# Padding, so that weights, tokens and every other buffer that TensorE reads begin at multiples of 512 bytes

**Trace summary.** The page is one execution under the profiler, slowest core; times in us unless marked ns, Lnnn a source line. Parts: engine busy times, 40 slices in busy tenths (PEclk is TensorE's granted clock), DMA queues, the critical chain, the costliest instruction groups (busy, mean ns, idle before and its releaser), DMA issues.

```text
span 2189.1 us, 31792 instructions
## 1 busy us (share of the span) xinstructions
PE 2151.9 (98%) x13336; PEld 1915.5 (88%) x13336; DVE 1543.9 (71%) x1736; ACT 1336.1 (61%) x1580; POOL 42.8 (2%) x44
## 2 busy tenths in 40 slices
PE   7999999999999999999999899999999999999998
PEld 6899989888888888788888799998998999998986
DVE  5565565699889899988999776666554576666554
ACT  4544436587777777777777474574543654755543
POOL 0000000100000000000000000000110000000100
PEclk9999999999999999999999999999999999999999
DMA  8455554499999999999999555644655565535652
GB/s 277 133 194 179 190 171 140 134 356 351 341 341 363 333 359 343 357 333 355 349 357 362 187 178 162 190 135 137 200 193 192 173 188 161 177 135 154 193 193 77
DMA packets 301591, 511.46 MB, mean 234 GB/s; under 512 B 10496, under 2 KB 177536, under 8 KB 301440
## 3 DMA queue, kind: packets, MB, share of 16 engines
q1 hardware_dynamic: 296464, 498.63, 67.3%
q10 hardware_dynamic: 4976, 10.70, 1.4%
HBM read 503.53 MB, written 1.05 MB: 230 GB/s over the span
## 4 chain that ended last, share of the span: by engine, by line
PE 94%; DVE 4%; issue 1%; ACT 1%; DMA 0%; DVEq 0%; ACTq 0%
PE bank L380 28%; PE bank L382 28%; PE bank L381 28%; PE bank L1744 1%; PE bank L407 1%; PE bank L1341 1%; PE bank L1220 1%; PE bank L413 1%; PE bank L1278 1%; PE bank L445 1%; DVE h L543 1%; DVE h L539 1%; DVE stats L532 1%; PE bank L2007 0%; PE bank L1983 0%
## 5 line engine op out<-in xcount | busy, mean ns | idle before, releaser
L360 DVE TENSOR_TENSOR w_low<-raw,w_high 128x1024 fp32r<-128x1024 f32 x938 | 1137.2, 1223 | 442.7 <-ACT w_high L349 422.5
L349 ACT CAST w_high<-raw 128x1024 fp32r<-128x1024 f32 x938 | 978.3, 1050 | 477.4 <-PE bank L382 453.8
L380 PE MATMUL bank<-x_high,w_high 128*128 128x256 f32 x1712 | 484.5, 283 | 0.0
L381 PE MATMUL bank<-x_low,w_high 128*128 128x256 f32 x1712 | 481.0, 281 | 0.0
L382 PE MATMUL bank<-x_high,w_low 128*128 128x256 f32 x1712 | 481.0, 281 | 0.0
L380 PEld LDWEIGHTS bank<-x_high,w_high 128*128 128x128 f32 x1712 | 322.6, 188 | 0.4
L381 PEld LDWEIGHTS bank<-x_low,w_high 128*128 128x128 f32 x1712 | 322.7, 188 | 0.2
L382 PEld LDWEIGHTS bank<-x_high,w_low 128*128 128x128 f32 x1712 | 322.6, 188 | 0.0
L380 PE MATMUL bank<-w_high,x_high 128*128 128x256 f32 (+1 forms) x712 | 239.7, 337 | 0.0
L381 PE MATMUL bank<-w_low,x_high 128*128 128x256 f32 (+1 forms) x712 | 236.6, 332 | 0.0
L382 PE MATMUL bank<-w_high,x_low 128*128 128x256 f32 (+1 forms) x712 | 236.6, 332 | 0.0
(11 more groups left out here) (335 smaller groups left out, 2951.7 us busy)
## 6 DMA issues: line engine op xcount, KB each, us to landing
raw<-in_moe_wd SPq DMA_DIRECT2D x88, 1024.0 KB, 5.3
raw<-in_w_in SPq DMA_DIRECT2D x84, 1024.0 KB, 5.5
raw<-in_moe_wg SPq DMA_DIRECT2D x80, 1024.0 KB, 5.5
raw<-in_moe_wu SPq DMA_DIRECT2D x80, 1024.0 KB, 5.6
raw<-in_w_up SPq DMA_DIRECT2D x32, 1024.0 KB, 5.6
raw<-in_w_down SPq DMA_DIRECT2D x32, 1024.0 KB, 4.9
raw<-in_w_out SPq DMA_DIRECT2D x16, 1024.0 KB, 4.9
raw<-in_ffn_wg SPq DMA_DIRECT2D x11, 1024.0 KB, 5.2
```

Source lines behind the costliest of these rows:

```text
L349: q.copy(high, raw).then_inc(st.cast, 1)
L360: q.tensor_tensor(low, raw, high.bitcast(F32), ALU.subtract).then_inc(st.low_made, 1)
L380: T.matmul(out, stationary[0], moving[0], start=start, stop=False, skip_group_check=True)
L381: T.matmul(out, stationary[0], moving[1], start=False, stop=False, skip_group_check=True)
```

**Starting point.**

| | before |
|---|---|
| time, median of 3 runs | 2189.95 us (2189.89 to 2190.05) |
| profiled execution: time, span | 2190.46 us, 2189.1 us |
| TensorE matmul busy | 2151.9 us, 98% |
| VectorE busy | 1543.9 us, 71% |
| ScalarE busy | 1336.1 us, 61% |
| granted TensorE clock, mean | 0.998 |
| chain that ended last | TensorE 94%, VectorE 4% |
| DMA | 511.46 MB, mean 234 GB/s |

**Reference program.**

```python
def first_block(x, ...):
    h = layer_norm(x, ln_in_g, ln_in_b)
    for layer in range(DEPTH):                      # DEPTH = 2, D_MODEL = 1024, SEQ = 256
        proj = h @ w_in[layer]
        ...                                          # pool_mixer, stick_breaking_attention
        mix = jnp.concatenate([y_pool, y_sb], axis=-1) @ w_out[layer]
        h = layer_norm(DN_ALPHA * h + mix, ln1_g[layer], ln1_b[layer])
        if layer % 2 == 0:
            f = swiglu(h, ffn_wg[i], ffn_wu[i], ffn_wd[i])          # D_FF = 2816
        else:
            f = moe_ffn(h, moe_router[i], moe_wg[i], moe_wu[i], moe_wd[i])   # top 2 of 8, 2816 wide
        h = layer_norm(DN_ALPHA * h + f, ln2_g[layer], ln2_b[layer])
    return h

def second_block(x, ...):
    for l in range(DEPTH):
        z = rms_norm(x, norm1_g[l]) @ w_in[l]
        ...                                          # hgrn2_chunked, dilated_window_attention
        y = (jax.nn.sigmoid(za) * (o_hg @ w_branch_a[l]) + jax.nn.sigmoid(zb) * (o_att @ w_branch_b[l]))
        x = x + y @ w_out[l]
        h2 = rms_norm(x, norm2_g[l])
        x = x + jnp.square(jax.nn.relu(h2 @ w_up[l])) @ w_down[l]
    return rms_norm(x, final_norm_g)
```

**Modification.** Three unused buffers are put among the allocations: 120 floats behind `router` in `Chip`, 56 floats behind the constants of the first block, and 184 floats in the experts' area, where the two small buffers `slot_gate` and `over_gate` also move ahead of the large ones. No instruction is added or removed; only the addresses of the buffers behind these places move.

```diff
+PAD, PAD_FIRST, PAD_MOE = 120, 56, 184
...
         self.router = self.sb("router", KT * E).rearrange("p (k e) -> p k e", k=KT)
+        self.sb("pad", PAD)
         self.router_split = self.sb("router_split", KT * 2 * E, F32R).rearrange("p (k e) -> p k e", k=KT)
...
         self.counts = take("counts", E)
+        self.slot_gate, self.over_gate = take("slot_gate", 4), take("over_gate", TT)
+        take("pad", PAD_MOE)
         self.split = [take(n, TT * D, TT, dt=F32R) for n in ("h_high", "h_low")]
         self.pick = take("pick", TT * 2 * P, TT, dt=F32R)
         self.pickT = [take(f"pickT{i}", TT * P, TT, dt=F32R) for i in range(4)]
-        self.slot_gate, self.over_gate = take("slot_gate", 4), take("over_gate", TT)
...
             const = take("const", A["const_first"].shape[1])
+            take("pad", PAD_FIRST)
```

**Estimate beforehand.** The prediction took TensorE, busy 98% of the span, to bound the kernel, through matmul count times pitch. 23 us less at 512 columns and zero at 256 gave 2190 - 23 = 2167 us, range 2120 to 2200.

**After the run.** New time over old: 0.9963, so close to no change.

| | before | after |
|---|---|---|
| time, median | 2189.95 us (7 runs, 2189.78 to 2190.22) | 2181.8 us (7 runs, 2181.59 to 2182.95) |
| profiled execution's span | 2189.1 us | 2180.6 us |
| TensorE matmul busy | 2151.9 us | 2141.6 us |
| TensorE weight load busy | 1915.5 us | 1927.0 us |
| granted TensorE clock | 0.998 | 0.997 |

The ratio is 0.9963, 95% interval 0.9952 to 0.9975: 8.15 us faster, about a third of the 23 us that were forecast.

What follows compares the result with a forecast made beforehand.

Steps and rivals of the forecast that it cites:

- That one offset for all operands shortens 512 columns: 512-column matmuls with weights moving: equal offsets cost 6 ns less each, 23 us less in all, 19 us in the experts.
- That 256 columns would come out at zero: 256-column matmuls with x or weights moving: counted as zero, between 22 us less and 15 us more.
- two readings: 256-column matmuls: two small penalties that add, 22 us less, or a cost of equal offsets, 15 us more.
- The forecast's strongest rival: Equal offsets make operand reads collide: 256 columns take 283 ns, 512 gain nothing, 2205 us; slower had chance 0.22.
- Where the buffers lie: Operand addresses before the change, by buffer sizes: weights 32 bytes past a multiple of 512, x on one.
- That the loads might not keep up: Expert weight loads: 362 GB/s needed against 353, so part of the 19 us may return as waits.
- A far larger gain, kept as possible: Matmul pitch: possible if most of the 28 to 48 extra periods came from the offsets; no separate chance given.

**Why the prediction was wrong in size.**

**What the outcome comes from.** TensorE sets the end (busy 98% of the span, before and after), and the start-to-start distance of its matmuls depends on how far apart the moving and the still operands begin, counted modulo 256 bytes. The padding gave weights, tokens and activations the same offset. That took 20.8 us from the 3816 matmuls of 512 columns that did not have it yet, and added 11.9 us to the 6624 of 256 columns with x, and the span fell by 8.5 us, the time by 8.15. With x (the tokens as `x_high` and `x_low`) alone put 32 bytes off again, 9.4 us of the first came back, and 256 columns became 18.3 us cheaper, more than the padding had cost them: 2173.2 us. The 2181.8 us lie inside the forecast range of 2120 to 2200, but the gain was 8.15 us where 23 were forecast.

**That one offset for all operands shortens 512 columns: right.** The prediction took it from one form, mlp_hid, that had equal offsets already and was 6 ns shorter. It stayed at 227 ns from start to start, and the other forms, with medians of 231 to 236 ns before, now have 226 to 227 ns too. The term was 23 us for 3816 matmuls and measured 20.8, which is 5.5 ns each.

**That 256 columns would come out at zero: wrong, and this is the step that failed.** The prediction named two readings, 22 us less (two small penalties that add) or 15 us more (equal offsets cost something), and took the middle. The second was true: +8.3 us with x moving and +3.6 us with weights moving, 11.9 in all. It could have been had from the rows: the 256-column form att_o_att, with equal offsets before the change, stood at 283 ns, and 281 and 279 became exactly that. The same inference that was trusted at 512 columns was not trusted at 256. With it the sum would have been 2190 - 23 + 15 = 2182 us; measured were 2181.8. That it would have come so close is partly luck, as both terms are too large, 23 for 20.8 and 15 for 11.9. The forecast's strongest rival (2205 us, 256 columns at 283 ns and no gain at 512) had the first half right and the second wrong.

**Where the buffers lie: wrong, without effect on the sum.** The prediction put x on a multiple of 512 bytes and the weights 32 past one, from the buffer sizes alone. They lay at 128 and 160 past one, since something is allocated ahead of the first buffer. Only the distance of 32 bytes between weights and x entered the sum, and that was right. That the distance is what counts was shown by moving everything: with all operands at 0, 128 or 160 past a multiple of 512, the kernel took 2182.25, 2181.8 and 2181.93 us.

**That the loads might not keep up: it did not happen.** Between 800 and 900 us the loads went from 353 to 361 GB/s and TensorE stayed at 100.00 us busy of 100. Long distances between starts, over 245 ns, rose in sum only from 24.7 to 26.6 us at 512 columns.

**A far larger gain, kept as possible: no.** At equal offsets 512 columns still take 227 ns from start to start in the median, and true multiples of 512 bytes took nothing off. The Trainium skill, "TensorE: Matmul & The Clock Gate", section "Wait — 56ns, not 53.3ns?", has 215.7 ns for back-to-back matmuls of 512 columns. Here, with fp32r operands and a weight load for each matmul, it is 227 ns, and no run tells which of these makes the 11 ns.

**How two operands meet.** Each product of this kernel is three matmuls, two with the high half of the still operand and one with the low half, and the traces show a matmul's weight load beside the matmul ahead of it. In one run only the low half of each hidden buffer (mlp_hid, ffn_hid, moe_hidT) was put 32 bytes off. With mlp_hid the second matmul of the three, beside whose stream that half is loaded, grew from 226.7 to 239.0 ns from start to start, though its own operands had not moved; the third, which multiplies by the displaced half, stayed at 227.4 to 228.1 ns. The Trainium skill, the same page, section "Step-by-step: what each phase is for", says that TensorE has two independent read ports in SBUF and that loading the next tile's weights takes no read bandwidth from the running matmul. The 239.0 ns differ from that: the place of the loaded operand changed the pace of the running one. Reads that collide in SBUF could explain it, but no run tests that. Two things stay open besides: why the first of the three matmuls grew by 6 ns as well, and why still operands 192 bytes above the moving ones gave a mixture (389 ns for the second matmul of the three, as at equal offsets, and 393 for the third).

**What to carry to other kernels.**

Where TensorE runs back to back with a weight load for each matmul, compare the starting addresses of moving and still operands modulo 256 bytes (a period that one run shows), not their alignment: here the same offset gained 5 to 6 ns per matmul of 512 columns and cost 1.5 to 3 ns per matmul of 256 columns. So a buffer that serves only one width should be placed for that width; x moved off by 32 bytes here was worth another 8.6 us. Read the real addresses from the built program, and when a trace has one form that already meets the new condition, take its duration for every form of that width, also where it is the unwelcome one.

**What was unexpected of the hardware.**

- Equal offsets are best for 512 moving columns (227 ns from start to start, against 233 otherwise) and worst of what was tried for 256 columns with x moving (120.8 ns against 117.8 with x 32 bytes above the weights, 119.3 with it 32 below and 119.9 with it 128 above).
- A distance of 256 bytes acts as none (390 ns at 512 columns), 128 bytes do not (395 ns).
- One displaced half of the still operand costs the three matmuls of a product as much as both displaced, 700 ns against 681, and the largest part falls on the matmul ahead of the one that uses it (400 ns instead of 389).
